# Feed-forward first product: high and low rows in one buffer, one 512-column matmul into the two halves of a bank, four banks a block

### What does this kernel compute?

```python
def squared_relu_mlp(x, w1, w2):
    return jnp.square(jax.nn.relu(x @ w1)) @ w2
...
        x = x + jnp.concatenate([mix_out, cross], axis=-1) @ w_out
        x = x + squared_relu_mlp(rmsnorm(x, norm_ffn[i]), w_ff1[i], w_ff2[i])
```

### Which lines change?

The high and the low part of `hT` become two halves of one buffer. In the first product one matmul with 512 moving columns (256 of the high part, 256 of the low) replaces the two of 256 that used the high part of the weights; its two results land in the two halves of a bank. The low part of the weights is still moved over the high rows alone, into the first half. So a block needs four banks instead of two. Afterwards the two halves have to be added: ScalarE copies the second halves out, VectorE adds the first halves to them, and one more VectorE instruction makes the squared relu in SBUF. The block-0 job takes the banks of the first accumulator and 6, 7, every later one those of the second and 4, 5; the second product accumulates in the first accumulator's and 6, 7.

```diff
-    "x_turn": ..., "relu2": (1.3, 1.5, 0), ...
+    "x_turn": ..., "relu2": (1.3, 2.6, 0), ...
...
-        self.work(1.06, 1.23 * on, 2.88 if form == "feat" else 2.72)
+        self.work(1.06, 1.23 * on, {"feat": 2.88, "wide": 2.78}.get(form, 2.72))
...
     def x_norm(self, i):
+        self.misc = (4, 5, 6, 7)
...
-        self.pair = b.banks[0] // 2
+        self.pair = (b if b.banks[0] < 4 else a).banks[0] // 2
+        self.last_pairs = (a.banks, b.banks)
...
-        up_banks = [(6, 7), (4, 5)]
+        a_banks, b_banks = self.last_pairs
+        up_banks = [a_banks + (6, 7), b_banks + (4, 5)]
...
-                self.step("ff_split", nf=nf, b=b, f=job.dve)
+                self.step("ff_split", nf=nf, b=b)
...
-            job = Job(self, up_banks[b % 2], True, True)
-            self.block("feat", "hT", ("w_ff1", i), b * COLS, job, lambda: relu2(job, b))
+            job = Job(self, up_banks[b > 0], True, True)
+            self.block("wide", "hT", ("w_ff1", i), b * COLS, job, lambda: relu2(job, b))
...
-                acc.extend(self.accumulators())
+                acc.extend((Job(self, a_banks, False, True), Job(self, (6, 7), False, True)))
...
-        hT = (sb("hT_hi", [P, 8, SEQ], F32R), sb("hT_lo", [P, 8, SEQ], F32R))
+        hT2 = sb("hT", [P, 2, 8, SEQ], F32R)
+        hT = (hT2[:, 0], hT2[:, 1])
...
+                    elif s["form"] == "wide":
+                        for c in range(UK):
+                            kt = s["at"][0][c]
+                            for f in range(4):
+                                o = ps[:, job.banks[f], :]
+                                n = slice(c * COLS + f * P, c * COLS + (f + 1) * P)
+                                pe.matmul(o.rearrange("p (a b) -> p a b", a=2), wh[:, n], hT2[:, :, kt, :], start=first and c == 0, stop=False,
+                                          skip_group_check=True)
+                                mm = pe.matmul(o[:, 0:SEQ], wl[:, n], hT2[:, 0, kt, :], start=False, stop=last and c == UK - 1,
+                                               skip_group_check=True)
...
                     for h in range(2):
-                        ins = act.activation(r[:, h * COLS:(h + 1) * COLS], ps[:, job.banks[h], :], ACT.Relu)
+                        b = job.banks[2 * h]
+                        c = r[:, h * COLS:(h + 1) * COLS].rearrange("p (a b) -> p a b", a=2)
+                        ins = act.activation(c, ps[:, b:b + 2, SEQ:2 * SEQ], ACT.Copy)
...
-                    act.wait_ge(dve_free, s["f"])
+                    act.wait_ge(ff_r, s["nf"])
...
                     for h in range(2):
-                        c = r[:, h * COLS:(h + 1) * COLS]
-                        ins = dve.tensor_tensor(c, ps[:, job.banks[h], :], c, ALU.mult)
+                        b = job.banks[2 * h]
+                        p = ps[:, b:b + 2, :]
+                        c = r[:, h * COLS:(h + 1) * COLS].rearrange("p (a b) -> p a b", a=2)
+                        ins = dve.tensor_tensor(c, p[:, :, 0:SEQ], c, ALU.add)
                     ins.then_inc(dve_free, 1)
+                    dve.wait_ge(dve_free, job.dve)
+                    dve.scalar_tensor_tensor(out=r[:, :], in0=r[:, :], scalar=0.0, in1=r[:, :], op0=ALU.max, op1=ALU.mult).then_inc(ff_r, 1)
```

More of the change, by code:

```diff
@@ L71 @@
     "d_turn": (0.5, 0, 0.34), "d_av": (1.2, 0, 0.64), "o_scale": (0, 1.4, 0), "x_score": (0, 0.7, 1.72), "x_exp": (1.3, 0, 0), "x_norm": (0, 0.9, 0),
-    "x_turn": (0.6, 0, 0.45), "x_out": (0.6, 0.7, 1.72), "relu2": (1.3, 1.5, 0), "ff_split": (1.06, 1.23, 0), "ssq": (1.5, 0, 0), "xn": (0, 1.5, 0),
+    "x_turn": (0.6, 0, 0.45), "x_out": (0.6, 0.7, 1.72), "relu2": (1.3, 2.6, 0), "ff_split": (1.06, 1.23, 0), "ssq": (1.5, 0, 0), "xn": (0, 1.5, 0),
     "x_add": (0, 1.5, 0), "sgu_sq": (1.2, 0, 0), "sgu_red": (0, 1.2, 0), "sgu_scale": (0, 1.0, 0), "sgu_mix": (0, 1.0, 0.86), "sgu_mask": (0, 1.2, 0),
@@ L516, in ffn @@
         assert not self.threads
+        self.misc = (4, 5)
         what, gain = "store", None
@@ L890, in bass_trunk @@
         d_nb, d_p, d_a = sem("d_nb"), sem("d_p"), sem("d_a")
-        ff_hi, ff_lo = sem("ff_hi"), sem("ff_lo")
+        ff_r, ff_hi, ff_lo = sem("ff_r"), sem("ff_hi"), sem("ff_lo")
         sg_in, sg_w, sg_sq, sg_red, sg_v = sem("sg_in"), sem("sg_w"), sem("sg_sq"), sem("sg_red"), sem("sg_v")
```

### What did one profiled run look like?

One profiled execution on the slowest core, in us unless ns is written; L12 is line 12 of the kernel. 1 busy time (PEld: TensorE's weight loads), 2 busy tenths in 40 slices (PEclk: granted clock), 3 DMA queues, 4 the chain that ended last, 5 costly groups with the idle time before them and its releaser, 6 DMA issues.

```text
span 1826.4 us, 27829 instructions
## 1 busy us (share of the span) xinstructions
PE 1799.0 (99%) x10596; PEld 1588.4 (87%) x10596; DVE 1123.0 (61%) x1434; ACT 1003.6 (55%) x1601; POOL 317.4 (17%) x615
## 2 busy tenths in 40 slices
PE   7999999999999999999999999999999999999999
PEld 5999878899987778899988888999899987889998
DVE  5777765565555665565556545555677886555555
ACT  5665765454455666544455645444566666545443
POOL 3443450000003131000001400000144355000000
PEclk9999999999999999999999999999999999999999
DMA  6544434555555433455556435555554444355553
GB/s 228 170 150 154 139 116 140 183 186 188 192 173 185 152 126 127 159 195 188 187 184 208 161 127 184 189 190 186 179 171 154 150 145 131 114 194 185 187 191 130
DMA packets 85280, 305.76 MB, mean 167 GB/s; under 512 B 9632, under 2 KB 11040, under 8 KB 85152
## 3 DMA queue, kind: packets, MB, share of 16 engines
q1 hardware_dynamic: 84576, 302.88, 50.2%
q10 hardware_dynamic: 576, 1.12, 0.2%
HBM read 302.91 MB, written 1.05 MB: 166 GB/s over the span
## 4 chain that ended last, share of the span: by engine, by line
PE 95%; ACT 2%; DVE 2%; issue 1%; DMA 0%; ACTq 0%; DVEq 0%
PE ps L1129 18%; PE ps L1131 18%; PE ps L1130 18%; PE ps L1140 10%; PE ps L1142 10%; PE ps L1141 10%; PE ps L1223 2%; PE ps L1273 2%; PE ps L1293 2%; PE ps L1157 1%; PE ps L1165 1%; ACT w_hi_t L1318 0%; DVE w_lo_t L1546 0%; PE ps L1185 0%; PE ps L1282 0%
## 5 line engine op out<-in xcount | busy, mean ns | idle before, releaser
L1546 DVE TENSOR_TENSOR w_lo_t<-raw,w_hi_t 128x1024 fp32r<-128x1024 f32 x570 | 707.7, 1245 | 506.7 <-ACT w_hi_t L1318 505.3
L1318 ACT ACTIVATE w_hi_t<-raw 128x1024 fp32r<-128x1024 f32 x570 | 601.5, 1060 | 451.2 <-PE ps L1131 208.8
L1140 PE MATMUL ps<-hT_hi,w_hi_t 128*128 128x256 f32 x1536 | 437.5, 285 | 0.0
L1142 PE MATMUL ps<-hT_hi,w_lo_t 128*128 128x256 f32 x1536 | 434.5, 283 | 0.0
L1141 PE MATMUL ps<-hT_lo,w_hi_t 128*128 128x256 f32 x1536 | 434.5, 283 | 0.0
L1129 PE MATMUL ps<-w_hi_t,act_hi 128*128 128x512 f32 x832 | 328.1, 394 | 0.0
L1130 PE MATMUL ps<-w_lo_t,act_hi 128*128 128x512 f32 x832 | 324.2, 390 | 0.0
L1131 PE MATMUL ps<-w_hi_t,act_lo 128*128 128x512 f32 x832 | 324.0, 389 | 0.0
L1141 PEld LDWEIGHTS ps<-hT_lo,w_hi_t 128*128 128x128 f32 x1536 | 294.5, 192 | 1.6
L1140 PEld LDWEIGHTS ps<-hT_hi,w_hi_t 128*128 128x128 f32 x1536 | 294.5, 192 | 1.7
L1142 PEld LDWEIGHTS ps<-hT_hi,w_lo_t 128*128 128x128 f32 x1536 | 294.5, 192 | 0.0
(11 more groups left out here) (207 smaller groups left out, 2023.0 us busy)
## 6 DMA issues: line engine op xcount, KB each, us to landing
raw<-in_wstream SPq DMA_DIRECT2D x570, 512.0 KB, 3.3
mix<-in_mem SPq DMA_DIRECT2D x4, 256.0 KB, 5.9
x<-in_x SPq DMA_DIRECT2D x1, 1024.0 KB, 9.7
wsT<-in_sgu_wT ACTq DMA_DIRECT2D x1, 512.0 KB, 4.6
sgain<-in_sgu_gain ACTq DMA_DIRECT2D x1, 512.0 KB, 5.5
out<-x SPq DMA_DIRECT2D x1, 512.0 KB, 2.8
out<-x SPq DMA_DIRECT2D x2, 256.0 KB, 2.0
consts_sb<-in_consts SPq DMA_DIRECT2D x1, 384.0 KB, 11.1
```

What stands on the lines that cost most here:

```text
L1140: pe.matmul(o, wh[:, n], ah, start=first and c == 0 and f % 2 == 0, stop=False, skip_group_check=True)
L1142: mm = pe.matmul(o, wl[:, n], ah, start=False, stop=last and c == UK - 1, skip_group_check=True)
L1318: act.activation(w_hi_t[:, u % RING, :], raw[:, u % RING, :], ACT.Copy).then_inc(w_hi, 1)
L1546: dve.tensor_tensor(w_lo_t[:, u % RING, :], raw[:, u % RING, :], w_hi_t[:, u % RING, :].bitcast(F32), ALU.subtract)\
```

### How fast was the old version?

| what | value |
|---|---|
| median of 3 runs | 1828.21 us (1827.42 to 1828.57) |
| profiled execution | 1828.28 us |
| its span | 1826.4 us |
| TensorE matmul (PE) busy | 1799.0 us, 99%, 10596 matmuls |
| TensorE weight load (PEld) busy | 1588.4 us, 87% |
| VectorE (DVE) busy | 1123.0 us, 61% |
| ScalarE (ACT) busy | 1003.6 us, 55% |
| chain that ended last | PE 95%, ACT 2%, DVE 2%, issue 1% |
| matmuls of the form "feat", 256 columns | 1536 on each of L1140, L1141, L1142 |

### What did the forecast say?

TensorE was taken to bound the kernel where the change acts; 1828.2 us less 11.5 us over 128 first-product units gave 1816.7, put at 1816.2 us for a slightly longer first matmul, range 1812.5 to 1820.5 us.

### Faster or slower?

The kernel needs nearly the same time, 0.37% less.

The kernel with the change took 1821.59 us (median of 7 runs, 1820.45 to 1821.69); the kernel before, run beside it, took 1828.21 us (1827.22 to 1828.78). The ratio is 0.9963 with a 95% interval from 0.9954 to 0.9972: faster by 6.6 us, where 12 us had been forecast, and 1.1 us above the end of the forecast range. The profiled execution took 1821.69 us, 6.6 us less than the one before. Of the seven executions, four had a mean granted TensorE clock of 0.998 of full speed and took 1821.59 to 1821.69 us; three had 0.999, as the profiled execution of the kernel before, and took 1820.45 to 1820.92 us.

The account below looks back on a forecast made before the run.

Parts of the forecast that it names:

- the half us by which the forecast went below its own sum: Whole kernel: the sum gave 1816.7 us, put at 1816.2 us because the 229 ns hold a slightly longer first matmul.
- TensorE bounds the stretch, and what goes from it goes from the total: Feed-forward: TensorE, busy 99% of the span, sets the pace; the 11.5 us saved all lie on the chain ending last.
- A new unit takes 8 x (229 + 120 ns) = 2.79 us: First product: each of 128 units takes 2.79 us instead of 2.88, saving 11.5 us.
- The 229 ns hold a slightly longer first matmul: Second-product unit whose pace was read: its 229 ns include a longer first matmul, so 1816.2 us instead of 1816.7.
- The longer work behind a block hides: ScalarE and VectorE after a block: about 5 us grows to 6 to 8 us, within 11 us, so no wait.
- a room of 11 us: After a block: four second-product units, 4 x 2.75 us, before the nearest user of the results or freed banks.
- The dearer reads of two banks: Work after a block: somewhat dearer reads, with a VectorE pass of about 1.2 us, make 5 us into 6 to 8.
- The strongest other side: First product: columns from two places, 255 ns instead of 229, cost 27 us more, 1843 us; slower by over 0.2%: 0.04.

### Why the forecast had the direction and missed the size

The main cause of the measured gain: the first product of the feed-forward is paced by TensorE alone, and each pair of matmuls, 512 and 256 columns, that replaced three of 256 takes 347 or 353 ns instead of 360. With the 512-column matmul alone put back as two of 256, and everything else of the change kept, the kernel took 1827.77 us, the time of the kernel before (1827.84 us). So the whole gain comes from that one replacement.

Why it was 6.6 and not 12 us has two causes in the traces.

- *Pace.* Each length by itself goes at 120 ns (256 columns) and 227 ns (512 columns), 347 ns a pair. In alternation that starts behind a unit of 512-column matmuls a pair takes 353 ns. Such are 100 of the 128 units, and their gain is 0.06 us each instead of the 0.09 forecast. In the other 28 units, behind transposes, alternation costs nothing, a pair takes 347 ns, and the gain is 0.10 us. With the matmuls in another order, eight of 512 and then eight of 256, the kernel took 1816.46 us, 4.0 us under the kernel after at the same granted clock of 0.999 (5.1 us under its median of 1821.59 us).
- *Clock.* In the profiled execution the granted clock fell to 0.51 for about 3.5 us in the attention, outside the change, which cost 1.7 us. Four of the seven executions have the lower mean clock of 0.998 and took 1821.59 to 1821.69 us; the three at 0.999 took 1820.45 to 1820.92 us, at the edge of the forecast range (1812.5 to 1820.5 us). So it was chance which of the two the median showed. With the 512 columns laid contiguous three of five executions had 0.998; the other runs and the kernel before, run beside them, had 0.999 throughout. Why the fall comes with these two kernels alone is open.

Against the forecast of 12.0 us: the first product gave 8.5 instead of 11.5 us, 3.0 less; the second product behind it took 0.9 us more; the clock cost 1.7 us; the half us by which the forecast went below its own sum did not come; and 0.8 us came from the start of the kernel and small differences elsewhere. Together that is 5.3 us, the difference to the 6.6 us measured within rounding.

Step by step:

- *TensorE bounds the stretch, and what goes from it goes from the total.* Right. Its busy time fell by 6.5 us and the total by 6.6 us, the matmuls at half the clock included.
- *A new unit takes 8 x (229 + 120 ns) = 2.79 us, so 0.09 us less, 11.5 us over 128 units.* This is the term that was mis-sized, and the step that failed. Where pairs take 353 ns a unit takes 8 x 353 ns = 2.83 us; by whole blocks of four units, 11.52 us became 11.29, in 24 of the 32 blocks. Over all 128 units the first product took 8.5 us less. The arithmetic added two paces that were each read from a run of one length, and no row of the kernel before alternates between them. It also put the second product at nothing: the unit behind an alternating block takes 2.78 us instead of 2.75, 0.9 us in all.
- *The 229 ns hold a slightly longer first matmul, so the time will be a little lower still.* Wrong. That unit of 512-column matmuls came directly behind 256-column ones; its first distance was 0.24 us and its mean 229 ns, while later ones run at 227. What looked like a start cost to be taken off was the cost of changing from short to long, and the new unit makes that change 8 times. Its size could not be read off there either: a change up costs 0.03 us over the matmuls behind it and a change down gives 0.01 us back, and eight times the two would be about 0.16 us a unit, where alternation cost 0.05 us or nothing.
- *The longer work behind a block hides.* Right. It grew from 4.8 to 6.0 us, where 6 to 8 us had been forecast, against a room of 11 us. The dearer reads of two banks that the forecast allowed for did not come: copy and sum took 1.09 and 1.29 us as before. The run with all of the added work kept and the matmuls put back measured no difference (ratio 0.9999, 0.9990 to 1.0008).
- *The strongest other side: a matmul that fetches its columns from two places is slower.* It does not happen. With the columns laid contiguous the kernel took 1821.27 us, against 1821.59 with them split, and with only split 512-column matmuls in the unit they were 227 ns apart.

The Trainium skill ("TensorE: Matmul & The Clock Gate", Back-to-back issue gap) says that in a stream of weight loads and matmuls the spacing is set by both operations, pipelined. Every matmul here has its own weight load, but no run varies the loads. For such a stream the section gives about 131 ns at 512 columns; here they were 227 ns apart. For a single matmul it gives N / 2.4 + 2.5 ns, 109 and 216 ns for 256 and 512 columns; here they were 120 and 227 ns in steady runs, and the measurements decide.

What stays open is why alternation costs, and why only in some stretches. The split source is excluded: laid contiguous, the pairs still took 353 ns. The alternation of high and low weights and the change of bank are excluded for matmuls of equal length alone. The runs don't show what inside TensorE takes longer when a 512-column matmul follows a shorter one.

### What carries over to other kernels?

Where TensorE is the bound and short matmuls share their weights, joining two of 256 columns into one of 512 pays about 13 ns each (2 x 120 against 227 ns); if the neighbours have another length, it paid 7 to 13 ns here. Try a unit's matmuls grouped by length as well as alternating: here the order alone was worth 4.0 us of 1820.5 at equal clock, although it lost 0.3 us in the stretches where alternation was free. When a sum adds paces from two different streams, look for a place in the trace where one stream turns into the other. The turn tells that the sum is not exact, and not by how much: multiplied by the number of turns it would have forecast a loss here. And before a difference of 1 us is put down to the change, compare the granted clock of each execution and look for where it falls.

### What did the hardware show that was not expected?

The distance between matmul starts depends on what ran before. A 512-column matmul is 227 ns from its successor in a steady run; behind a run of 256-column ones the first is 0.24 us and the first eight together 1.84 us instead of 1.81 us. Strict alternation of the same matmuls has two paces in one kernel: 353 ns a pair behind a unit of 512-column matmuls (0.24 us from the 512-column matmul to the next, 0.11 to 0.12 us from the 256-column one), and 347 ns, the sum of the two steady paces, behind transposes of 128 columns. The granted clock was at full speed in all the stretches of the first product shown here, so it has no part in these paces; in the attention it fell to 0.51 for about 3.5 us in two of the six traces and cost 1.7 us. An added VectorE pass over 1024 elements behind each of 32 blocks (1.22 us each, 36 us more of VectorE work in all) cost nothing that could be measured.
